# Score products in tiles of 64 rows by 64 columns, x1 handed over in two parts, and other places for TensorE's idle products

## The chip, the cores and the metric

The kernel runs on all 8 cores of one Trainium2 chip, as one program that every core executes on its own 64 of the 512 tokens; the cores exchange nothing. The metric is the device time in microseconds of the slowest core. The time before is 420.11 us, the median of three runs (418.07 to 442.25).

## What is computed

One layer of a decoder block. The change touches the differential attention (its scores), the first layer norm, and the first product behind it:

```python
    q = _partial_rope(q.reshape(bsz, seq, N_HEADS, 2, HEAD_DIM), cos, sin)
    k = _partial_rope(k.reshape(bsz, seq, N_HEADS, 2, HEAD_DIM), cos, sin)
    ...
    # differential attention, 8 heads, 2 components of 64 dimensions each
    s = jnp.einsum('bqhcd,bkhcd->bhcqk', q_blk, kf) * scale
    p = jax.nn.softmax(s, axis=-1)
    a = p[:, :, 0] - lam * p[:, :, 1]
    ...
    merged = g_conv * (y_conv @ w_conv_out[l]) + g_attn * (y_attn @ w_attn_out[l])
    x = _layernorm(ALPHA * x + merged @ w_o[l], ln1_g[l], ln1_b[l])          # this is x1
    # PEER: queries, scores against 2 x 128 keys, top 16, 128 experts a token
    q = (xc @ w_pq).reshape(PEER_CHUNK, PK_HEADS, 2, PK_HALF)
    ...
    u_sel = u_tab[e_idx]; v_sel = v_tab[e_idx]
    act = gelu(einsum('thkd,td->thk', u_sel, xc)); w = g * act
    x = _layernorm(ALPHA * x + einsum('thk,thkd->td', w, v_sel), ln2_g[l], ln2_b[l])
```

## The kernel before

**Two stages.** In the first, weights arrive as 112 panels of 128 x 1024 float32 (512 KB each) in a ring of 24 slots (`Ring`, lines 146 to 189), and TensorE multiplies them one after another in a fixed order, `ORDER` (line 70). SP issues the loads; each load into a used slot waits for TensorE's count `used`. In the second, GpSimd gathers 128 expert rows (64 of `u_tab`, 64 of `v_tab`) of 512 KB each into the same ring by indirect DMAs (line 1034); the first of them needs the first picked experts, which need `x1`. Each engine runs its own list of instructions in the order in which the code writes it; semaphores hold them together, and nothing is scheduled by a tool.

**The start.** `key(0)` (line 429) is the key product of head 0 for all 512 tokens: 24 products of 128x512, in four waves of two chunks of x, each wave with its high, low-weight and low-x part. ScalarE makes `x_hi` (line 667), VectorE `x_lo` (line 764), GpSimd `wk_lo` (line 400), each as its panel lands. Ahead of it TensorE multiplies zeros, 9 products of `keep_clock` (line 465) on `qT`, which VectorE has cleared (line 755). `spread_rows` (lines 415 to 421) copies the positions and the lambda vectors to all partitions by two products with one row of ones; it stands inside `key(0)`, behind its first wave. VectorE needs its first result for the rotation tables (line 769), after the four `x_lo`.

**The scores.** `score(pair)` (line 495) makes the scores of two heads and two components: 4 products, each with 64 columns of `qT` as weights and 512 columns of `kT`. `qT[:, component]` has all 128 partitions, of which the 64 of the other component are zero, so that each product goes over 128 rows. The two heads of a pair write to the two halves of the PSUM partitions, the components to two banks. `score(0)` and `score(1)` stand together behind `key(5)`, `score(2)` and `score(3)` behind the second part of the convolution.

**x1.** Behind the product with `w_o`, TensorE repeats the norm's gain and shift over the partitions (line 216), multiplies one idle product (line 621), averages the moments (line 238) and multiplies five idle products (line 623). VectorE subtracts, scales, and writes `x1` in one operation of 512 columns (line 261). TensorE transposes it by four products (line 281), ScalarE copies them out in two (lines 1111 and 1112), and `queries(0)` (line 1042) multiplies with the chunks 0 to 3 once the first copy is there and 4 to 7 after the second. Then come a copy, two transposes, a copy and `score(0)` of the PEER part (line 1054), and `pick(0, 0)` on VectorE, behind which the gathers begin.

## Time and profile before

| | |
|---|---|
| three runs | 442.25, 418.07, 420.11 us |
| the profiled execution | 417.97 us; its slowest core's span 416.2 us |
| spans of the 8 cores | 408.5 to 416.2 us |
| TensorE, matmuls | 280.7 us busy, 67% of the span |
| VectorE | 208.9 us, 50% |
| GpSimd | 175.1 us, 42% |
| ScalarE | 64.7 us, 16% |
| DMA | 128.57 MB, 309 GB/s on the mean |
| chain that ended last | PE 48%, DMA 22%, issue 11%, DVE 10%, POOL 5% |

Core 4 is the slowest core, and rows without a core's name are of core 4. Times in a row are microseconds from the start of that core's span. PE is TensorE, PEld its weight loads, DVE VectorE, ACT ScalarE, POOL GpSimd, SP SyncE. A float32 product stands in the records as two, one behind the other on its tile; the tile is given as rows*columns of the array (128*64).

### The profile page before, as it was taken

How to read it: one execution, taken by the hardware profiler on the slowest of the kernel's cores; microseconds unless marked ns; L12 is line 12 of the kernel's file. 1: busy time of each engine (PE TensorE's matmuls, PEld its weight loads, DVE VectorE, ACT ScalarE, POOL GpSimd, SP SyncE). 2: the span in 40 equal slices, each digit the busy share in tenths (PEclk: the TensorE clock that was granted, in tenths of full speed). 3: DMA queues.
4: the chain of work that ended last, by engine and by line, in shares of the span. 5: the costliest groups of instructions: out<-in, count | busy, mean ns of one | idle time of the engine just before them, and what ended most of it. 6: DMA issues, size and time to landing. Idle time of an engine off the chain costs nothing.

```text
span 416.2 us, 5101 instructions; the slowest of 8 cores (408.5 to 416.2 us)
## 1 busy us (share of the span) xinstructions
PE 280.7 (67%) x1998; PEld 173.6 (42%) x1998; DVE 208.9 (50%) x480; ACT 64.7 (16%) x108; POOL 175.1 (42%) x149
## 2 busy tenths in 40 slices
PE   7999999999999999988414185507730076300673
PEld 5685747878348875365201052404310032100331
DVE  3698996643110321228359973779147710387103
ACT  4333043422212220111114110001100000000000
POOL 4263140450000000003758876677567765666420
PEclk9899999999899999989955586857995579855898
DMA  7999999999999879993999899999999999999981
GB/s 191 308 341 339 335 335 350 339 323 357 303 367 349 304 309 336 349 328 96 337 329 314 236 288 313 345 322 347 316 341 322 320 319 328 305 309 352 322 296 38
DMA packets 29154, 128.57 MB, mean 309 GB/s; under 512 B 4025, under 2 KB 4669, under 8 KB 22218
## 3 DMA queue, kind: packets, MB, share of 16 engines
q0 software_dynamic: 18592, 67.14, 49.7%
q1 hardware_dynamic: 10240, 60.90, 43.0%
q8 instruction: 16, 0.26, 0.2%
q10 hardware_dynamic: 298, 0.20, 0.2%
q14 instruction: 8, 0.07, 0.0%
HBM read 127.96 MB, written 0.26 MB: 308 GB/s over the span
## 4 chain that ended last, share of the span: by engine, by line
PE 48%; DMA 22%; issue 11%; DVE 10%; POOL 5%; another core or an unknown queue 2%; ACT 0%; POOLq 0%; DVEq 0%; SPq 0%
DMA ring<-in_v_tab,expert 15%; PE proj L184 13%; PE scores L454 8%; DMA ring<-in_u_tab,expert 6%; PE scores L1099 6%; PE scores L557 5%; POOL ring L1034 5%; DVE ring L1218 4%; PE proj L481 4%; PE proj L454 3%; PE turn L491 2%; PE scores L505 2%; PE proj L574 2%; DMA ring<-in_panels 2%
## 5 line engine op out<-in xcount | busy, mean ns | idle before, releaser
L1099 PE MATMUL scores<-ring,diagonal 128*64 128x256 f32 x512 | 77.5, 432 | 108.5 <-DVE diagonal L1229 87.4
L1034 POOL DMA_INDIRECT ring<-in_u_tab,expert x64 | 65.8, 1028 | 134.2 <-DVE expert L1203 103.5
L1218 DVE SCALAR_TENSOR_TENSOR ring<-ring,x_both 128x1024 f32<-128x1024 f32 x64 | 77.2, 1225 | 65.1 <-DMA ring<-in_u_tab,expert 38.9
L1099 PEld LDWEIGHTS scores<-ring,diagonal 128*64 128x64 f32 x512 | 40.9, 153 | 146.2 <-DVE diagonal L1229 74.4
L1034 POOL DMA_INDIRECT ring<-in_v_tab,expert x64 | 74.9, 1171 | 36.6 <-issue 21.4
L400 POOL TENSOR_TENSOR wk_lo<-ring,wk_hi 128x1024 fp32r<-128x1024 f32 x8 | 20.8, 2604 | 35.0 <-ACT wk_hi L634 35.0
L184 PE MATMUL proj<-ring,own 128*64 128x512 f32 x128 | 30.0, 622 | 0.0
L1145 ACT ACTIVATE weight<-dots 128x16 f32<-128x16 f32 x4 | 0.9, 216 | 131.4 <-DVE ring L1218 131.4
L408 POOL TENSOR_TENSOR rows_lo<-ring,rows_hi 128x1024 fp32r<-128x1024 f32 x4 | 10.4, 2647 | 18.4 <-ACT rows_hi L660 18.4
L184 PEld LDWEIGHTS proj<-ring,own 128*64 128x64 f32 x128 | 9.3, 143 | 18.6 <-issue 18.6
L481 PE MATMUL proj<-ring,own 128*64 128x128 f32 x256 | 15.1, 274 | 0.0
L184 PE MATMUL proj<-ring,x1T 128*64 128x256 f32 x128 | 14.5, 380 | 0.5 <-issue 0.5
L481 PEld LDWEIGHTS proj<-ring,own 128*64 128x64 f32 x256 | 14.1, 137 | 1.3 <-issue 1.3
L454 PE MATMUL scores<-x_hi,wk_hi 128*128 128x512 f32 x48 | 13.4, 412 | 0.3 <-ACT x_hi L667 0.3
L454 PE MATMUL scores<-x_hi,wk_lo 128*128 128x512 f32 x48 | 13.2, 408 | 0.5 <-POOL wk_lo L400 0.5
L454 PE MATMUL scores<-x_lo,wk_hi 128*128 128x512 f32 x48 | 12.9, 402 | 0.4 <-DVE x_lo L764 0.4
L1244 DVE SCALAR_TENSOR_TENSOR x<-x,scores 128x256 f32<-128x256 f32 x2 | 0.8, 421 | 23.4 <-PE scores L1099 23.4
L1066 PE MATMUL scores<-sub_keys,pqT 128*64 128x128 f32 x32 | 3.6, 360 | 12.9 <-ACT pqT L1122 10.2
L794 DVE TENSOR_TENSOR kT<-kT,k_partner 128x512 f32<-128x512 f32 x8 | 11.8, 1476 | 0.3
L184 PEld LDWEIGHTS proj<-ring,x1T 128*64 128x64 f32 x128 | 9.4, 137 | 4.7 <-issue 0.9
L900 DVE TENSOR_TENSOR conv<-zT,conv_w 128x512 f32<-128x512 f32 x2 | 1.4, 692 | 19.6 <-ACT zT L718 19.6
L454 PEld LDWEIGHTS scores<-x_hi,wk_lo 128*128 128x128 f32 x48 | 9.5, 199 | 2.9 <-POOL wk_lo L400 0.9
(224 smaller groups left out, 406.2 us busy)
## 6 DMA issues: line engine op xcount, KB each, us to landing
ring<-in_panels SPq DMA_DIRECT2D x53, 1024.0 KB, 19.6
ring<-in_panels SPq DMA_DIRECT2D x6, 512.0 KB, 9.9
sub_keys<-in_sub_keys_columns SPq DMA_DIRECT2D x1, 1024.0 KB, 5.2
ring<-in_u_tab,expert POOLq DMA_INDIRECT x64
ring<-in_v_tab,expert POOLq DMA_INDIRECT x64
own<-in_own_columns SPq DMA_DIRECT2D x1, 256.0 KB, 16.3
mask<-in_mask SPq DMA_DIRECT2D x1, 256.0 KB, 24.4
x<-in_own_rows SPq DMA_DIRECT2D x1, 256.0 KB, 21.0
```

The lines of the kernel that those rows point to most:

```text
L184: last = self.nc.tensor.matmul(out[OWN * half:OWN * half + OWN], left(c), panel[:, HALF * half + columns.start:HALF * half + columns.stop] ...
L400: self.nc.gpsimd.tensor_tensor(self.wk_lo[:, head % 2], ring.panel(pool, FIRST[f"k{head}"]), self.wk_hi[:, head % 2].bitcast(F32), ALU.sub ...
L408: self.nc.gpsimd.tensor_tensor(self.rows_lo[:, n], ring.panel(pool, FIRST["x_rows"] + n), self.rows_hi[:, n].bitcast(F32), ALU.subtract).t ...
L454: last = nc.tensor.matmul(out, by[:, P * c:P * c + P], x[:, c], start=(at == 0), stop=(at == len(order) - 1))
L481: nc.tensor.matmul(out[OWN * parity:OWN * parity + OWN, at], self.own[:, k], panel[:, P * k:P * k + P], start=(k == 0), stop=(k == DT - 1))
L491: last = nc.tensor.matmul(halo[TILE * tile:TILE * tile + TILE, at], self.halo_tile[:, k], panel[:, P * k:P * k + P], start=(k == 0), stop= ...
L505: last = nc.tensor.matmul(scores[OWN * parity:OWN * parity + OWN, 2 * (pair % 2) + component], self.qT[:, component, j, OWN * half:OWN * h ...
L557: last = nc.tensor.matmul(scores[:, c % 4], rows[:, tile, P * c:P * c + P], probs[:, tile], start=(n == 0), stop=(n == len(passes) - 1))
L794: v_.tensor_tensor(self.kT[:, slot], self.kT[:, slot], self.k_partner[:], ALU.add).then_inc(self.k_ready, 1)
L1034: self.nc.gpsimd.indirect_dma_start(self.shared.ring.rows[:, self.slot(n)], None, self.a[("u_tab", "v_tab")[table]][0], bass.IndirectOffse ...
L1099: last = nc.tensor.matmul(self.sums[part][OWN * half:OWN * half + OWN], self.diagonal[:, fold % 2, k], rows[:, first:first + HALF // 2], s ...
L1218: v_.scalar_tensor_tensor(rows, rows, 1.0, self.x1_both[:], ALU.mult, ALU.mult, accum_out=self.dots[:, fold, k:k + 1]).then_inc(self.dotte ...
```

## The change

Four edits:

- **Scores.** `qT` loses its zero halves: it is `[P, PAIRS, P]` instead of `[P, 2, PAIRS, P]`, written by one copy of ScalarE instead of two, and cleared by a memset of 512 columns instead of 1024. A score product takes only the 64 partitions of its component, of `qT` and of `kT`, and so goes over 64 rows.
- **The start.** 7 idle products instead of 9, then `spread_rows`, then 3 idle products into a bank of `scores`; one more idle product before the third product of `key(0)` and one before its fifth.
- **x1.** No idle product ahead of the moments' average and 2 instead of 5 behind it. `x1` is written in two operations of 256 columns; each half is transposed by two products into a bank of its own and copied out by one operation of ScalarE.
- **queries.** `queries` takes the chunks in the order 0, 1, 4, 5 and then 2, 3, 6, 7, as the halves of `x1` give them.

```diff
+X1_HALVES = (WO_CHUNKS[:DT // 2], WO_CHUNKS[DT // 2:])
...
-                ("q_rot", [P, 4, 2 * PAIRS, HALF_ROT], F32), ("qT", [P, 2, PAIRS, P], F32),
+                ("q_rot", [P, 4, 2 * PAIRS, HALF_ROT], F32), ("qT", [P, PAIRS, P], F32),
...
-        def key(head, between=None, place=0):
+        def key(head, between=None, places=()):
...
-                if between and at == place:
+                if at in places:
                     between()
...
+                    dims = slice(HD * component, HD * component + HD)
                     last = nc.tensor.matmul(
                         scores[OWN * parity:OWN * parity + OWN, 2 * (pair % 2) + component],
-                        self.qT[:, component, j, OWN * half:OWN * half + OWN], self.kT[:, head % KEY_SLOTS], start=True, stop=True)
+                        self.qT[dims, j, OWN * half:OWN * half + OWN], self.kT[dims, head % KEY_SLOTS], start=True, stop=True)
...
         pe.wait_ge(self.qT_clear, 1)
-        keep_clock(turn["q"], self.qT[:, 0, 0:2].rearrange("p a n -> p (a n)"), 9)
-        key(0, spread_rows, 6)
+        idle = self.qT[:, 0:2].rearrange("p a n -> p (a n)")
+        keep_clock(turn["q"], idle, 7)
+        spread_rows()
+        keep_clock(scores[:, 3], idle, 3)
+        key(0, lambda: keep_clock(scores[:, 3], idle, 1), (2, 4))
...
-        keep_clock(scores[:, 0], merged, 1)
         self.norm.exchange(pe, shared.average, shared.turn.wait_free(pe, "moments1")[:, 0:2])
-        keep_clock(scores[:, 0], merged, 5)
+        keep_clock(scores[:, 0], merged, 2)
...
-        for component in range(2):
-            rows = slice(HD * component, HD * component + HD)
-            last = nc.scalar.activation(self.qT[rows, component], bank[rows].rearrange("p (j n) -> p j n", j=PAIRS),
-                                        ACT.Copy)
-        last.then_inc(turn.reading("q"), 1)
+        nc.scalar.activation(self.qT[:], bank.rearrange("p (j n) -> p j n", j=PAIRS), ACT.Copy).then_inc(turn.reading("q"), 1)
...
         self.norm.normalize(dve, chain, x1[:], turn["moments1"][:, 0:2],
-                            (turn.reading("moments1"), TURNS.index("moments1") // 2 + 1), shared.x1_ready)
+                            (turn.reading("moments1"), TURNS.index("moments1") // 2 + 1), shared.x1_ready, parts=2)
...
-                                   columns=slice(at, at + 2 * P), chunks=range(DT // 2 * half, DT // 2 * half + DT // 2))
+                                   columns=slice(at, at + 2 * P), chunks=X1_HALVES[half])
...
-        pe.wait_ge(shared.x1_ready, 1)
-        shared.turn_rows(nc, pe, "x1", lambda j: shared.x1[:, P * j:P * j + P])
+        halves = (scores[:, 1], shared.turn.wait_free(pe, "x1"))
+        for part, turned in enumerate((self.x1_half_turned, shared.turned)):
+            pe.wait_ge(shared.x1_ready, part + 1)
+            for j in range(2):
+                at = 2 * P * part + P * j
+                last = nc.tensor.transpose(halves[part][:, P * j:P * j + P], shared.x1[:, at:at + P], shared.identity[:])
+            last.then_inc(turned, 1)
...
+        x1T = self.x1T[:].rearrange("p (a j) c n -> p a j c n", a=2)
+
+        def half_out(part, bank):
+            return nc.scalar.activation(x1T[:, :, 2 * part:2 * part + 2, 0],
+                                        bank[:, 0:2 * P].rearrange("p (j a n) -> p a j n", j=2, a=2), ACT.Copy)
+
+        act.wait_ge(self.x1_half_turned, 1)
+        half_out(0, shared.scores[:, 1]).then_inc(self.x1T_half, 1)
+        half_out(1, shared.wait_turned(act, "x1")).then_inc(turn.reading("x1"), 1)
```

TensorE's program at its start, before: a row is a line of the code, the operation, what it writes and reads, its shape, the semaphores it waits for and how many follow alike.

```order
1 L468 MATMUL turn<-qT 128x256 [waits qT_clear]
2 L468 MATMUL turn<-qT 128x256 x8
3 L454 MATMUL scores<-x_hi,wk_hi 128x512 [waits x_hi_taken,wk_hi_taken]
4 L454 MATMUL scores<-x_hi,wk_hi 128x512 [waits x_hi_taken]
5 L454 MATMUL scores<-x_hi,wk_lo 128x512 [waits wk_lo_taken] x2
6 L454 MATMUL scores<-x_lo,wk_hi 128x512 [waits x_lo_taken] x2
7 L418 MATMUL turn<-k_partner,ones 128x512 [waits position_cast]
8 L420 MATMUL turn<-a_rows,ones 128x256 [waits lam_loaded]
```

And now:

```order
1 L469 MATMUL turn<-qT 128x256 [waits qT_clear]
2 L469 MATMUL turn<-qT 128x256 x6
3 L419 MATMUL turn<-k_partner,ones 128x512 [waits position_cast]
4 L421 MATMUL turn<-a_rows,ones 128x256 [waits lam_loaded]
5 L469 MATMUL scores<-qT 128x256 x3
6 L455 MATMUL scores<-x_hi,wk_hi 128x512 [waits x_hi_taken,wk_hi_taken]
7 L455 MATMUL scores<-x_hi,wk_hi 128x512 [waits x_hi_taken]
8 L469 MATMUL scores<-qT 128x256
9 L455 MATMUL scores<-x_hi,wk_lo 128x512 [waits wk_lo_taken] x2
10 L469 MATMUL scores<-qT 128x256
11 L455 MATMUL scores<-x_lo,wk_hi 128x512 [waits x_lo_taken] x2
```

The two products of `spread_rows`, the second with its wait for the loads of lambda, stand ahead of every key product now, and idle products stand where TensorE waits for the first wave.

TensorE's program between the product with `w_o` and the first queries, before:

```order
388 L216 MATMUL scores<-z_rows,choose 128x512 [waits ln1_loaded,x1_loaded]
389 L216 MATMUL scores<-z_rows,choose 128x512
390 L468 MATMUL scores<-mergedT 128x256
391 L238 MATMUL turn<-ln1_own,average 128x2 [waits ln1_moments_ready,turn_read0]
392 L468 MATMUL scores<-mergedT 128x256 x5
```

And now:

```order
391 L217 MATMUL scores<-z_rows,choose 128x512 [waits ln1_loaded,x1_loaded]
392 L217 MATMUL scores<-z_rows,choose 128x512
393 L239 MATMUL turn<-ln1_own,average 128x2 [waits ln1_moments_ready,turn_read0]
394 L469 MATMUL scores<-mergedT 128x256 x2
395 L1077 MATMUL scores<-identity,x1 128x128 [waits x1_ready,turn_read1]
396 L1077 MATMUL scores<-identity,x1 128x128
397 L1077 MATMUL turn<-identity,x1 128x128 [waits x1_ready]
398 L1077 MATMUL turn<-identity,x1 128x128
```

Four idle products are gone, and the four transposes, which stood together behind one wait for `x1`, are two pairs with a wait each.

## Rows read from the trace of the kernel before

**Rows 1.** Part 2 of the page: the DMA engines' busy tenths, 40 slices.

```profile
DMA  7999999999999879993999899999999999999981
```

**Rows 2.** Spans and mean granted clock of two cores.

```profile
core 1: 414.7 us, clock 0.832
core 4: 416.2 us, clock 0.844
```

**Rows 3.** TensorE's longest wait from 0 to 200 us: total, times, longest.

```profile
PE scores L1066 <- issue: 2.3, 1, 2.3
```

**Rows 4.** The chain that ended last: start, duration, what.

```profile
13.33 22.22 PE scores L454 x90
...
54.31 3.58 PE scores L505 x16
...
87.83 3.58 PE scores L505 x16
```

**Rows 5.** Timeline around scores 2 and 3: start, duration, engine, line, tile, shape, records.

```profile
82.23 3.71 PE L481 MATMUL proj<-ring,own 128*64 128x128 f32 x64
85.88 1.96 PE L491 MATMUL turn<-ring,halo_tile 128*32 128x128 f32 x64
87.76 3.65 PE L505 MATMUL scores<-kT,qT 128*64 128x512 f32 x16
```

**Rows 6.** Stretches: length, each engine's busy time, granted clock, DMA share, GB/s.

```profile
13.00:17.00 4.00, 4.00 (x12) 2.85 (x11) 1.23 (x1) 2.08 (x2) 0.00 (x0) 0.58 1.00 364
...
177.00:181.00 4.00, 4.00 (x13) 3.23 (x13) 1.95 (x5) 0.51 (x2) 0.00 (x0) 0.57 0.95 326
...
188.00:192.00 4.00, 4.00 (x37) 2.82 (x39) 3.65 (x22) 1.08 (x2) 0.00 (x0) 1.00 0.02 4
```

**Rows 7.** Timeline of core 4's first 20 us.

```profile
2.00 6.52 PE L468 MATMUL turn<-qT 128*128 128x256 f32 x18 [2.00 <-DVE qT L755]
...
11.77 1.12 PE L418 MATMUL turn<-k_partner,ones 1*128 1x512 f32 x2
...
12.74 0.59 PE L420 MATMUL turn<-a_rows,ones 1*128 1x256 f32 x2
...
17.07 1.23 DVE L764 TENSOR_TENSOR x_lo<-ring,x_hi 128x1024 fp32r<-128x1024 f32 x1 [0.41 <-ACT x_hi L667]
...
19.06 1.29 PE L454 MATMUL scores<-x_hi,wk_hi 128*128 128x512 f32 x5
```

**Rows 8.** Timeline of core 1: three places in its first 24 us, and line 216.

```profile
13.66 2.07 PE L418 MATMUL turn<-k_partner,ones 1*128 1x512 f32 x2
...
16.31 1.23 DVE L764 TENSOR_TENSOR x_lo<-ring,x_hi 128x1024 fp32r<-128x1024 f32 x1 [1.44 <-ACT x_hi L667]
...
23.52 0.85 PE L454 MATMUL scores<-x_hi,wk_hi 128*128 128x512 f32 x3
...
179.84 1.98 PE L216 MATMUL scores<-z_rows,choose 4*128 4x512 f32 x4
```

**Rows 9.** One stretch of core 1, columns as in the stretches above.

```profile
14.00:22.00 8.00, 8.00 (x17) 5.15 (x17) 6.36 (x9) 2.12 (x2) 2.42 (x1) 0.50 1.00 342
```

**Rows 10.** Timeline of core 4 from the norm to the first queries.

```profile
174.60 1.98 PE L216 MATMUL scores<-z_rows,choose 4*128 4x512 f32 x4
...
177.04 0.28 PE L238 MATMUL turn<-ln_own,average 128*128 128x2 f32 x2
...
177.19 4.09 PE L468 MATMUL scores<-mergedT 128*128 128x256 f32 x10
...
178.74 0.75 DVE L261 SCALAR_TENSOR_TENSOR x<-x,ln_root,ln_shift 128x512 f32<-128x512 f32 x1
...
181.11 0.60 PE L281 MATMUL turn<-identity,x 128*128 128x128 f32 x4
181.75 0.38 ACT L1111 ACTIVATE x1T<-turn 128x256 f32<-128x256 f32 x1 [3.58 <-PE turn L281]
...
182.23 3.67 PE L184 MATMUL proj<-ring,x1T 128*64 128x256 f32 x32 [0.52 <-issue]
```

**Rows 11.** DMA issues: KB each, median us to landing.

```profile
own_position<-in_own_position POOLq DMA_DIRECT2D x1, 0.5 KB, 8.7
```

More of the change, by code:

```diff
@@ L524, in tensor @@
         key(4)
-        key(5, turn_queries, 2 * DT)
+        key(5, turn_queries, (2 * DT,))
         score(0)
@@ L968, in __init__ @@
         self.gathered = [ctx.enter_context(nc.semaphore(f"gathered{n}")) for n in range(SLOTS)]
-        (self.keys_loaded, self.stack_loaded, self.pq_done, self.x1T_half, self.x1T_copied, self.x1_copied, self.x1_both_ready, self.q_scored,
+        (self.keys_loaded, self.stack_loaded, self.pq_done, self.x1_half_turned, self.x1T_half, self.x1T_copied, self.x1_copied, self.x1_both_ready, self.q_scored,
          self.s_ready, self.picked, self.top_ready, self.shares_done, self.dotted, self.gelu_done, self.weight_ready,
          self.added, self.first_summed, self.normed, self.stored, self.steps) = sems(
-            nc, ctx, "keys_loaded stack_loaded pq_done x1T_half x1T_copied x1_copied x1_both_ready q_scored "
+            nc, ctx, "keys_loaded stack_loaded pq_done x1_half_turned x1T_half x1T_copied x1_copied x1_both_ready q_scored "
             "s_ready picked top_ready shares_done dotted gelu_done weight_ready added first_summed normed stored peer_steps")
@@ L1002, in sync @@
         a, shared = self.a, self.shared
-        sp.wait_ge(shared.x1_ready, 1)
+        sp.wait_ge(shared.x1_ready, 2)
         self.norm.load(sp, self.norm_rows, a["ln2_g"], a["ln2_b"])
@@ L1109, in scalar @@
         proj, turn = shared.proj, shared.turn
-        bank = shared.wait_turned(act, "x1").rearrange("p (j a n) -> p j a n", j=4, a=2)
-        nc.scalar.activation(self.x1T[:, 0:4, 0], bank[:, :, 0], ACT.Copy).then_inc(self.x1T_half, 1)
-        nc.scalar.activation(self.x1T[:, 4:8, 0], bank[:, :, 1], ACT.Copy).then_inc(turn.reading("x1"), 1)
+        x1T = self.x1T[:].rearrange("p (a j) c n -> p a j c n", a=2)
[5 more added lines that the diff above has]
+        half_out(1, shared.wait_turned(act, "x1")).then_inc(turn.reading("x1"), 1)
         for fold in range(FOLDS):
```

## Prediction

> **What bounds the kernel now.** I read the page first. Its DMA row is near full in all slices but one, the nineteenth, where the panels are all loaded and no gather has begun [rows 1]. That cuts the kernel in two stages. In the first TensorE sets the pace and not the DMAs: in 200 us it waits 2.3 us at the longest [rows 3], while the chain of waits runs through its products one after another [rows 4]. Whatever shortens a stretch of TensorE's work before the first picked expert therefore starts the gathers sooner; they cannot use the gap in which the DMA engines are busy 0.02 of the time [rows 6]. In the second stage the gathers keep the DMA engines near full to the end [rows 1], so that an earlier start should come out as an earlier end, unless all cores together run into a limit of the memory (a rival below). The granted clock is the third view: it is at half in 3.4 of the 4 us from 13 to 17 and again from 177 to 181 (a mean of 0.58 and 0.57 between the two levels, 2.4 and 1.2 GHz) [rows 6]. The edits at the start and at x1 meet exactly these two stretches.
>
> The sum is made against the profiled execution, 417.97 us: a span of 416.2 on core 4 [rows 2] and 1.8 around it. The runs shown had 418.07 and 420.11 besides, so their median lies 2.1 above my base.
>
> **Scores.** Two calls of `score` together are 16 records in 3.58 us, and this stands in the chain twice [rows 4]. They have tiles of 128*64, two of which fit beside each other. Now each product has 64 rows, so four tiles (two components by two heads) touch different quarters of the array, different PSUM banks by component, different partitions by head. The trace has no tile of 64 rows. The nearest rows are a step from two column tiles to four: 64 records of 128 columns take 3.71 us at 128*64 and 1.96 at 128*32, a factor of 1.89 [rows 5]. With that factor 3.58 becomes 1.89, a gain of 1.7 a time and 3.4 in all. The bounds: nothing, if tiles of different rows don't overlap, and 3.6, if they overlap fully. I take 3.4, since the column tiles are the nearest row. What follows the scores on TensorE is products whose panels wait in the ring, so the gain isn't handed to a wait. The copy of `qT` in one operation and the smaller memset save some 0.5 us each on engines that TensorE's work covers, at nothing; without that cover they would be a gain, too.
>
> A rule speaks against this edit: the Trainium skill (TensorEngine Tiling (Array Packing), Key Properties) says that a change of the tiling mode drains TensorE. Here the change from 128*32 to 128*64 falls between 85.88 + 1.96 and 87.76, with no gap [rows 5]. By the rule each call would pay at its start and end; by the row four changes cost nothing that can be read.
>
> **The start.** On core 4 the last `x_lo` is ready at 17.07 + 1.23 = 18.30 and key 1 begins at 19.06 [rows 7]. The two products that need it take about 0.4 us (18 products and all of keys 1 to 3, 90 in all, take 22.22, so 0.25 each [rows 4]), and so no more than 0.3 us can be won there. On core 1 the last `x_lo` is ready at 17.54 and key 1 begins at 23.52 [rows 8]: up to 5.5 us can be won, since the clock was at 0.50 from 14 to 22 [rows 9] and the spread rows, 2.07 us for the first product alone at that clock instead of 1.12 [rows 7, 8], stood between the waves. What TensorE did before the clock fell: short products with waits between them, then the products with one row. The change takes these out of the waves and fills the waits.
>
> What it adds: 12 idle products instead of 9. At the 6.52 us that 9 took, from 2.00 on [rows 7], seven take 5.1; the memset is shorter, so they end near 6.7. The spread rows add 1.6 (11.77 to 13.3), three idle products about 1.3 at full clock. That is 9.6, before the second wave can start in any case. The two fillers of 0.43 stand in waits for `wk_lo` and `x_lo`. One wait is moved ahead of all: line 420 waits for the four loads of lambda, and behind it stand the idle and all key products. Their landing isn't in the rows. A load of like size, issued by GpSimd in the same 2 us, took 8.7 us to land [rows 11], so lambda may come as late as about 11 us. Then key 0 starts near 12.9 (0.59 for line 420, 1.3 for the idle products), and its 24 products of 0.25 and two fillers end by 19.8, 0.7 us after the 19.06. So the edit is worth from a loss of about 0.7 on core 4 to a gain of 5.5 on core 1. For the end it counts less than for core 1: that core begins line 216 at 179.84 and core 4 at 174.60, 5.2 us earlier [rows 8, 10], and yet core 1 ends 1.5 us before core 4 [rows 2]. I take 1.2, nearer to the slowest core's row than to the other.
>
> **x1.** Before, the idle product at the front ends when the moments are long ready; without it the average starts 0.5 us sooner than its 177.04. The write of `x1` then starts at 178.2 instead of 178.74, and its first half (between 0.38, half of 0.75, and 0.75; I take 0.45) is there at 178.7. Now five idle products, 10 records in 4.09 us, hold TensorE until 181.11; the transposes, 0.60 for four, and a copy of 0.38 bring the first query product to 182.23 [rows 10]. After: two transposes (0.3 to 0.5) and a copy of 0.38 bring it to about 179.9, 2.3 us sooner. The second half is there before the first four chunks are multiplied, and `queries` takes 0, 1, 4, 5 first for this. All panels involved have landed.
>
> But the clock. Before, TensorE was busy for the whole of 177 to 181, was at half clock for 3.4 us of it, and ran the 3.67 us of `queries(0)` [rows 10] at full clock. After, TensorE has about 1.2 us of idle products, a gap, 0.5 of transposes and 1.0 of products in the same stretch. On core 1 the clock stayed at half for over 8 us, although TensorE was busy through most of them [rows 9]. So I expect it to stay at half until about 184.3, a second stretch of 3.4 us: of the 3.67 us, 2.2 are then done in the 4.4 us until 184.3, and the rest ends at 185.8 instead of 182.23 + 3.67 = 185.9. With the copies in between I take 0.4 as the gain. The bounds: 2.3 if the clock comes back as before, and a loss of 1.3 if all of `queries(0)` is at half clock (179.9 + 7.34 = 187.2).
>
> The Trainium skill (TensorE: Matmul & The Clock Gate, Part 4) says of transposes that they don't count as busy for the clock gate. By it the stretch after the idle products counts as less busy still, and the sum for x1 would be between the gain of 0.4 and the loss of 1.3; the rows here can't show it, since idle products stood around the transposes.
>
> **The sum.** 417.97 - 3.4 (scores) - 1.2 (start) - 0.4 (x1) = 413.0 us, 1.2% under its own base and 1.7% under the median.
>
> **The rivals.**
> - *The clock comes back at x1, too.* For it: the idle products left are two and the products begin earlier. 417.97 - 3.4 - 1.2 - 2.3 = 411.1; with more of core 1's 5.5 in it, 409.5. 15%.
> - *The score tiles don't overlap over rows.* Then line 505 takes its 3.58 twice again, and the change gives 1.6 in all: 416.4. For it: the trace only has overlapping columns. 12%.
> - *The tiles exclude each other: the other side.* If a quarter tile's product has to end before the next begins, 16 records of 0.43 us (3.58 over 8 pairs) take 6.9 instead of 3.58, twice, which is 6.6 more: 417.97 + 6.6 - 1.6 = 423.0, slower than before, by 1.2%. It decides as soon as fewer than two tiles run at a time. Against it: in the same array two and four tiles do overlap [rows 5]. 5%.
> - *The gathers take it back.* Core 1's 5.2 us more and 1.5 us less at the end show that starts and ends are only loosely tied. If the cores, which now start the gathers closer together, slow each other, some 3.5 of the 5.0 are lost: 416.5. 10%.
> - *All of the first queries at half clock.* 413.0 + 1.7 = 414.7. 3%.
> - The forecast as summed: 55%, and its own range is 411 to 415.5.
>
> **How the numbers follow.** The predicted time is 413.0. The range goes from 409.5 (full clock at x1 and core 1's gain in the end) to 417.5 (only the start and a run like the slower ones before); outside lie the exclusion of tiles and the tails, not quite 2 in 10. Faster by over 2% is below 411.7 against the median and below 409.6 against the profiled run; the first rival and the lower edge of the forecast give 0.20. Slower by over 2% needs 8.4 us more, which only the exclusion of tiles with a lost clock reaches: 0.02. The rest, 0.78, is within 2%, about what a measurement of this kernel can tell from no change.
>
> **What would show it.** Right: two calls of the score line take under 2 us with four records starting together; key 1 starts by 19.5 us on all cores, and line 217 begins under 172 us on core 4; the first query product starts about 2.3 us sooner after line 217 than the 7.6 us of before, at a granted clock of 0.5, and ends 11 us after it. Wrong: score records in pairs (second rival) or singly (third); a granted clock of 1.0 under the first queries (first rival); line 217 earlier by 4 us or more on all cores and an end that isn't (fourth). What would upset the sum most is a new stretch at half clock somewhere in keys 1 to 3, where every microsecond of it costs half of one.

## The result, and the profile after

| | before | after |
|---|---|---|
| median of 19 runs, us | 419.87 | 417.32 |
| lowest, us | 417.50 | 415.45 |
| ratio, with its 95% interval | | 0.9946 (0.9926 to 0.9967) |
| profiled execution, us | 417.97 | 417.14 |
| span of its slowest core (core 4), us | 416.2 | 415.3 |

The change makes the kernel 0.54% faster, 2.3 us (1.4 to 3.1 by the interval), and so no change by the 2% bound. The ratio is not the quotient of the two medians, because it leaves out the executions in which the cores of a die ran at a lower granted clock, whatever the kernel (four of the changed kernel's 19). I had forecast 413.0, a gain of 5.0 us against the profiled run: less than half of it came. In the profiles I compare stretches, as means over the eight cores: key 1 starts at 19.14 instead of 20.66, line 217 (216 before) at 172.80 instead of 176.04, on core 4 at 173.71 instead of 174.60.

The scores did what was hoped. The timeline of core 4 around scores 2 and 3, after (start, duration, engine, line, tile, shape, records), answers to [rows 5]:

```profile
86.07 1.96 PE L492 MATMUL turn<-ring,halo_tile 128*32 128x128 f32 x64
87.96 1.95 PE L507 MATMUL scores<-kT,qT 64*64 64x512 f32 x16
89.83 4.05 PE L482 MATMUL proj<-ring,own 128*64 128x128 f32 x64
93.81 1.95 PE L492 MATMUL turn<-ring,halo_tile 128*32 128x128 f32 x64
95.69 0.98 PE L482 MATMUL proj<-ring,own 128*64 128x128 f32 x13
98.39 3.06 PE L482 MATMUL proj<-ring,own 128*64 128x128 f32 x51 [1.72 <-issue]
```

Sixteen records take 1.95 us instead of 3.65; they start in fours, the first four within 0.02 us. From the first of them to the first record behind them it is 1.88 us instead of 3.48, twice, so 3.2 us in all, and the neighbours with 128*32 and 128*64 tiles follow without a gap. But look further down: after 13 records of the last convolution part TensorE stands still for 1.72 us, and "issue" means that the profile has nothing it waited for. A stop of this kind is called a gap below. The waits of TensorE on core 4 from 20 to 172 us (in total, times, longest) name the same line; in [rows 3] the longest of all was elsewhere:

```profile
PE proj L482 <- issue: 2.6, 2, 1.7
PE turn L282 <- DVE q_rows L805: 0.3, 1, 0.3
```

The start, after. First core 3, its timeline and one stretch of it (columns as in [rows 6]), then the timeline of core 4; they answer to [rows 7]:

```profile
9.98 1.22 PE L421 MATMUL turn<-a_rows,ones 1*128 1x256 f32 x2 [2.29 <-DMA a_rows<-in_lambda_k]
11.12 2.93 PE L469 MATMUL scores<-qT 128*128 128x256 f32 x6
13.49 1.41 PE L455 MATMUL scores<-x_hi,wk_hi 128*128 128x512 f32 x2
```

```profile
11.00:14.50 3.50, 3.50 (x9) 2.74 (x9) 3.50 (x3) 1.78 (x2) 0.43 (x1) 0.50 0.97 276
```

```profile
9.22 0.69 PE L421 MATMUL turn<-a_rows,ones 1*128 1x256 f32 x2 [0.90 <-DMA a_rows<-in_lambda_k]
...
12.09 1.42 PE L455 MATMUL scores<-x_hi,wk_hi 128*128 128x512 f32 x2
...
19.24 1.98 PE L455 MATMUL scores<-x_hi,wk_hi 128*128 128x512 f32 x8
```

The wait for lambda is real, and on core 3 it is 2.29 us; the idle products behind it run at half clock (six records in 2.93 us, granted clock 0.50). Key 1 comes by 19.24 on six cores, but at 21.04 on core 3 and 20.87 on core 7.

x1 on core 4, after, as [rows 10], then the stretches of core 4 (columns as in [rows 6]):

```profile
173.71 1.98 PE L217 MATMUL scores<-z_rows,choose 4*128 4x512 f32 x4
...
175.99 1.11 PE L469 MATMUL scores<-mergedT 128*128 128x256 f32 x4
178.29 0.66 PE L1077 MATMUL scores<-identity,x 128*128 128x128 f32 x2 [1.20 <-DVE x L262]
178.75 0.63 PE L1077 MATMUL turn<-identity,x 128*128 128x128 f32 x2
179.47 5.94 PE L185 MATMUL proj<-ring,x1T 128*64 128x256 f32 x32
```

```profile
177.00:181.00 4.00, 2.71 (x13) 1.75 (x14) 1.91 (x6) 0.86 (x3) 0.00 (x0) 0.53 1.00 332
181.00:184.00 3.00, 3.00 (x17) 1.86 (x16) 0.00 (x0) 0.00 (x0) 0.00 (x0) 0.50 1.02 360
184.00:188.00 4.00, 3.01 (x28) 1.87 (x25) 0.39 (x2) 0.77 (x2) 0.00 (x0) 0.99 0.71 256
```

The first query product starts 5.76 us after the norm's first one instead of 7.63, and then the clock stays at half until 184.1: the 32 records take 5.94 us instead of 3.67. They end 11.70 us after line 217 began; before it was 11.30.

### The profile page after: what moved, and what is told of

It is laid out like the page before. It is cut to its first block, busy times and chain, and to the rows that moved or that the text cites. A ratio compares the mean times of both kernels' runs of the same rounds, so it can differ in the third digit from the quotient of the medians.

```text
span 415.3 us, 5097 instructions; the slowest of 8 cores (411.0 to 415.3 us)
## 1 busy us (share of the span) xinstructions
PE 279.6 (67%) x1996; PEld 174.9 (42%) x1996; DVE 209.1 (50%) x481; ACT 63.9 (15%) x107; POOL 173.3 (42%) x149
## 4 chain that ended last, share of the span: by engine, by line
PE 42%; DMA 21%; DVE 18%; issue 10%; POOL 3%; another core or an unknown queue 3%; ACT 1%; SPq 0%; DVEq 0%; POOLq 0%
PE proj L185 12%; PE scores L1104 10%; DMA ring<-in_u_tab,expert 10%; DMA ring<-in_v_tab,expert 9%; PE scores L562 5%; DVE ring L1229 5%; PE proj L482 4%; POOL ring L1034 3%; DMA ring<-in_panels 3%; PE scores L455 3%; PE turn L492 2%; PE proj L579 2%; PE turn L282 1%; DVE kT L794 1%
## 5 line engine op out<-in xcount | busy, mean ns | idle before, releaser
L1104 PE MATMUL scores<-ring,diagonal 128*64 128x256 f32 x512 | 80.0, 453 | 105.8 <-DVE diagonal L1240 62.8
L1104 PEld LDWEIGHTS scores<-ring,diagonal 128*64 128x64 f32 x512 | 43.6, 160 | 143.4 <-issue 65.1
L1034 POOL DMA_INDIRECT ring<-in_v_tab,expert x64 | 73.8, 1153 | 36.0 <-issue 18.2
L185 PE MATMUL proj<-ring,own 128*64 128x512 f32 x128 | 28.3, 595 | 0.0
L185 PE MATMUL proj<-ring,x1T 128*64 128x256 f32 x128 | 16.7, 423 | 0.1
L185 PEld LDWEIGHTS proj<-ring,x1T 128*64 128x64 f32 x128 | 10.3, 153 | 5.7 <-issue 2.3
L1255 DVE SCALAR_TENSOR_TENSOR x<-x,scores 128x256 f32<-128x256 f32 x2 | 0.8, 422 | 23.5 <-PE scores L1104 23.5
L764 DVE TENSOR_TENSOR x_lo<-ring,x_hi 128x1024 fp32r<-128x1024 f32 x4 | 5.9, 1483 | 8.9 <-ACT x_hi L671 8.9
## 6 DMA issues: line engine op xcount, KB each, us to landing
ring<-in_panels SPq DMA_DIRECT2D x53, 1024.0 KB, 20.7
```

The source lines that it names most:

```text
L185: last = self.nc.tensor.matmul(out[OWN * half:OWN * half + OWN], left(c), panel[:, HALF * half + columns.start:HALF * half + columns.stop] ...
L1034: self.nc.gpsimd.indirect_dma_start(self.shared.ring.rows[:, self.slot(n)], None, self.a[("u_tab", "v_tab")[table]][0], bass.IndirectOffse ...
L1104: last = nc.tensor.matmul(self.sums[part][OWN * half:OWN * half + OWN], self.diagonal[:, fold % 2, k], rows[:, first:first + HALF // 2], s ...
```

## The experiments

Each kernel ran beside the kernel before on its chip; the ratio is its time to that one's. "Key 1", "to the norm" (key 1 to the first product of line 216 or 217) and "queries" (from there to the start of the last record of `queries(0)`) are means over the eight cores of one profiled execution; "gaps" is TensorE's idle time at three places of the convolution, which are found by counting records, as told below. e10 ran once, so it has no ratio.

| kernel | ratio (95%) | key 1 | to the norm | queries | gaps |
|---|---|---|---|---|---|
| before | 1 | 20.66 | 155.4 | 10.92 | 0.47 |
| after | 0.9946 (0.9926 to 0.9967) | 19.14 | 153.7 | 10.87 | 1.66 |
| e1, scores only | 0.9950 (0.9922 to 0.9978) | 21.21 | 153.1 | 10.17 | 1.47 |
| e2, start only | 0.9982 (0.9955 to 1.0009) | 19.39 | 156.0 | 10.36 | 0.40 |
| e3, x1 only | 1.0030 (1.0008 to 1.0051) | 19.57 | 155.4 | 10.35 | 0.27 |
| e4, after, 3 idle | 0.9915 (0.9881 to 0.9950) | 19.55 | 153.8 | 10.10 | 1.35 |
| e5, after, fewer bytes | 0.9960 (0.9933 to 0.9987) | 19.17 | 154.5 | 10.61 | 1.91 |
| e6, before, fewer bytes | 1.0001 (0.9964 to 1.0038) | 20.49 | 154.9 | 9.98 | 0.05 |
| e7, 3 idle, lambda later | 0.9947 (0.9912 to 0.9982) | 19.04 | 153.6 | 9.47 | 1.33 |
| e8, after, 4 idle | 0.9918 (0.9892 to 0.9944) | 18.78 | 153.6 | 9.69 | 1.40 |
| e9, scores late | 0.9937 (0.9905 to 0.9968) | 18.84 | 153.4 | 10.70 | 1.45 |
| e10, half a halo | | 19.24 | 152.3 | 11.16 | 1.18 |
| e11, late, 4 idle | 0.9906 (0.9873 to 0.9939) | 19.71 | 154.1 | 9.65 | 1.46 |
| e12, e11, lambda later | 0.9906 (0.9870 to 0.9941) | 18.88 | 153.2 | 9.86 | 1.05 |

**The three parts apart.** e1 is the kernel before with the scores' edit alone:

```diff
+                    dims = slice(HD * component, HD * component + HD)
...
-                        self.qT[:, component, j, OWN * half:OWN * half + OWN], self.kT[:, head % KEY_SLOTS], start=True, stop=True)
+                        self.qT[dims, j, OWN * half:OWN * half + OWN], self.kT[dims, head % KEY_SLOTS], start=True, stop=True)
```

> Only the scores' edit (tiles of 64 rows, one copy of `qT`) in the kernel before. Theory A, the gain is lost in waits inside the first stage: 16 score records take 1.95 us instead of 3.58, twice (3.3 us in all), but part of it comes back ahead of line 216 as waits of the convolution's products for their panels and of the turn of the queries for `q_rows`. Line 216 then starts 1.5 to 2.5 us sooner as a mean over the cores (176.04 before, so 173.5 to 174.5), and the time is about 0.996 of before. Rival B, the first stage passes everything on: line 216 starts 3.3 us sooner (172.7) with no new wait, time 0.992 if the gathers pass it on, and 0.997 or more if it is they that take it back.

Measured: 0.995, 2.1 us. TensorE is freed of 3.2 us, the way to the norm is 2.2 shorter, and the gaps grow by 1.0: theory A in its size. What the gaps wait for is another matter, and comes below.

e2 is the start's edit alone:

```diff
-        keep_clock(turn["q"], self.qT[:, 0, 0:2].rearrange("p a n -> p (a n)"), 9)
-        key(0, spread_rows, 6)
+        keep_clock(turn["q"], idle, 7)
+        spread_rows()
+        keep_clock(scores[:, 3], idle, 3)
+        key(0, lambda: keep_clock(scores[:, 3], idle, 1), (2, 4))
```

> Only the start's edit in the kernel before. Theory A: key 1 starts at 19.2 as a mean over the cores instead of 20.66, with the cores that get the lambda rows late still at 20 to 21; line 216 starts 1 to 1.5 us sooner in the mean, and the spread over the cores (172.96 to 179.84 before) shrinks to under 4 us. The time is 0.998 of before (0.996 to 1.000), since the slowest core to end is none of those that gain. Rival B, the later stages pass the start on in full, the late cores' gains too: 0.995 or lower. Rival C, the wait for lambda costs more than the clock gives: 1.001 or more.

Measured: 0.9982, a gain of 0.8 us that the interval (1.9 gained to 0.4 lost) doesn't tell from none. Key 1 came at 18.55 to 19.55 on seven cores and at 22.07 on core 7.

e3 is the edit at x1 alone:

```diff
-        keep_clock(scores[:, 0], merged, 1)
...
-        keep_clock(scores[:, 0], merged, 5)
+        keep_clock(scores[:, 0], merged, 2)
```

and the two halves of `x1` and the new order of the chunks with it.

> Only the edit at x1 in the kernel before (two parts, two idle products instead of six). Theory A, a second stretch at half clock takes the gain: the first query product starts about 5.8 us after the norm's first product instead of 7.6, the 16 chunks' products take 5.6 to 6.0 us instead of 3.67 on nearly all cores and end 11.4 to 11.7 us after it against 11.3 before; time 1.000 (0.999 to 1.001). Rival B, the products are as I had summed: a gain of 0.4 to 2.3 us, 0.995 to 0.999.

Measured: 1.003, slower by 1.3 us (0.3 to 2.1). The second half-clock stretch was there on five of the eight cores (core 4: `queries(0)` in 6.04 us). What I had not counted on is the other side: the kernel before doesn't always have its first one. In its own profile all eight cores had it; with the six idle products kept, 4 of 8 had it in e1, 5 in e2 and 3 in e6. Core 0 of e1 ran the same ten records in 2.40 us instead of 4.09:

```profile
171.22 1.98 PE L216 MATMUL scores<-z_rows,choose 4*128 4x512 f32 x4
...
173.80 2.40 PE L468 MATMUL scores<-mergedT 128*128 128x256 f32 x10
176.16 0.66 PE L281 MATMUL turn<-identity,x 128*128 128x128 f32 x4
177.34 3.67 PE L184 MATMUL proj<-ring,x1T 128*64 128x256 f32 x32 [0.52 <-issue]
```

So, up to the first query product, six idle products cost 6.12 or 7.63 us and give the full clock from there on (32 records in 3.67 us on all 32 cores); two cost 5.76 and mostly leave half clock. The "queries" column averages 10.36 over the four profiles with six idle products (before, e1, e2, e6) and 10.74 over the five with two (after, e3, e5, e9, e10).

**Idle products at x1.** e4 and e8 are the changed kernel with three and four; this is e8's edit:

```diff
-        keep_clock(scores[:, 0], merged, 2)
+        keep_clock(scores[:, 0], merged, 4)
```

> The changed kernel with three idle products behind the average's product instead of two. Theory A, the low clock under the first queries is set off by the thinned idle work: with a third product TensorE is busy for more of the gap, the clock comes back after one stretch of 3.4 us on most cores, `queries(0)` takes about 3.7 to 4.4 us and ends 9.6 to 10.2 us after line 217 instead of 11.4 to 11.7. If the gathers pass this on, the time is 0.990 to 0.992 of before; if not, it is as the change's 0.9946. Rival B, the number of idle products does not decide it: two low stretches as before on most cores, end at 11.4 to 11.8, time 0.994 to 0.996.

> The changed kernel with four idle products behind the average's instead of two. With three, the low clock lasted for two stretches on three of eight cores and one on five; the products ended as `x1` came. Theory A: a fourth holds the transposes back by about 0.5 us, but the low clock is one stretch on all cores, so the first queries take 3.7 to 4.0 us everywhere and end 9.9 to 10.1 us after line 217; time 0.990 to 0.992. Rival B: the second stretch doesn't depend on the idle work, three cores or more still have it, and the time is that of the two-product kernel or above, 0.994 or more.

Measured: 0.9915 and 0.9918. With three, the first queries still lost the clock on three cores; with four their last record started 3.3 to 3.6 us after the first on all eight (5.1 us and more on seven with the change's two). Core 4 of e8:

```profile
176.30 3.55 PE L469 MATMUL scores<-mergedT 128*128 128x256 f32 x8
179.69 0.38 PE L1077 MATMUL scores<-identity,x 128*128 128x128 f32 x2
...
180.59 3.67 PE L185 MATMUL proj<-ring,x1T 128*64 128x256 f32 x32 [0.30 <-issue]
```

```profile
176.00:180.00 4.00, 4.00 (x13) 3.30 (x14) 2.08 (x6) 0.83 (x2) 0.00 (x0) 0.57 0.95 330
180.00:184.00 4.00, 3.70 (x35) 2.69 (x33) 0.43 (x2) 0.66 (x2) 0.00 (x0) 1.00 0.99 342
```

In the trace the idle work does something: with two more idle products than the change has, the last record of the first queries starts 1.2 us sooner behind line 217 (9.69 instead of 10.87). The ratio of e8 is lower than the change's by 0.3%, also 1.2 us, but the two intervals overlap, and e7 below, with three idle products, is at 0.9947. So the device time doesn't show the gain by itself.

**What holds the convolution's products.** My theory after comparing the traces was panels that come too late. e5 and e6 load six pairs of panels for half of their columns, so that TensorE multiplies stale numbers in the other half:

```diff
+        if PAIR_SLOTS <= pair < PAIR_SLOTS + 6:
+            sp.dma_start(self.rows[:, 2 * s:2 * s + 2, 0:HALF], self.panels[pair][:, :, 0:HALF]).then_inc(self.loaded[s], 16)
+            return
```

> The changed kernel, with six of the panel pairs that the ring loads (the 13th to the 18th: the last of `b`, `k6`, `k7` and the first convolution parts) loaded for half their columns only, 3 MB less a core; the other half of those panels holds stale numbers, so the output isn't the reference's. Theory A, what holds the convolution's products is the rate at which the panels come in: the waits of line 482 (1.2 to 2.6 us a core in the changed kernel, 1.6 in the mean) vanish, key 1 to line 217 takes 152.0 us in the mean instead of 153.7, and the time is 0.990 to 0.992 of before instead of 0.9946. Rival B, the load of a panel is held by something else (its slot, the queue): the waits stay above 1 us and the time is as the change's, 0.994 to 0.996.

> The same cut of six pairs of panels in the kernel before. Theory A: TensorE there waits for panels by only 0 to 1.3 us a core, 0.5 in the mean, so line 216 comes 0.5 to 0.7 us sooner after key 1 and the time is 0.998 to 0.999 of before; with the run of the changed kernel beside it, the change itself is then worth 3.0 to 3.5 us where panels don't hold it, and 2.2 where they do. Rival C, panels are no cause at all: both kernels keep their times, 1.000 here. Rival D, fewer bytes early free the DMA engines for everything and the first stage gets shorter in both by as much, over 2 us.

Theory A fell. In e5 a panel pair landed 16.0 us after its issue (median, core 4) instead of 20.7, and the gaps were 1.91 us instead of 1.66; neither kernel was faster for 3 MB less a core. In e6 the small gaps of before went away, which I can't explain further.

What does hold them shows when TensorE's records are counted from its first. Whatever gap a kernel has stands at one of three counts: behind 470 records, behind 597 (598 in e9, e11 and e12, where the late scores are moved) or behind 725, where in all kernels but these three it is the largest. (The expectations call this "ahead of the 725th product"; counted are records, and the one behind the gap is the 726th.) With the weight loads and TensorE's semaphore instructions counted too, one place is 256 instructions from the next, give or take one, on all cores of all kernels. Before, the record behind the last gap is the 20th of the last part; after, with six records more at the start, the 14th. So in the rows of before, core 5 (the worst of them), 19 records stand ahead of the gap where after had 13:

```profile
99.90 1.30 PE L481 MATMUL proj<-ring,own 128*64 128x128 f32 x19
102.52 2.73 PE L481 MATMUL proj<-ring,own 128*64 128x128 f32 x45 [1.32 <-issue]
```

And a packet of the instruction queue goes ahead of it, 16,384 bytes long. The DMA queues of core 4, after, from 89.5 to 96.0, then from 96.0 to 96.3 (packets, MB, share): the one instruction packet between 89.5 and 102.7 begins at 96.09, and the record behind the gap comes 2.30 later, at 98.39.

```profile
q1 hardware_dynamic: 277, 2.02, 101.0%
```

```profile
q1 hardware_dynamic: 9, 0.07, 67.8%
q8 instruction: 1, 0.02, 18.2%
```

Over all cores and kernels the gaps end 2.2 to 3.5 us after such a packet begins. Two kernels were made to break this. e10 leaves out half of the first part's halo products:

```diff
-            for k in range(DT):
+            steps = DT if part else DT // 2
+            for k in range(steps):
...
-                                            panel[:, P * k:P * k + P], start=(k == 0), stop=(k == DT - 1))
+                                            panel[:, P * k:P * k + P], start=(k == 0), stop=(k == steps - 1))
```

> The changed kernel with half of the halo products of the first convolution part left out (32 products and their 32 weight loads, about 1 us of TensorE; the halo of the first columns is wrong by it). Theory F (TensorE waits for instructions): the gap still stands ahead of the 725th product by count, which is now 32 products further on in the program: 45 records into the last part's own products instead of 13, on all cores. Rival B (something of the program: a panel, a semaphore, a bank): it stays 13 records into them. The time says nothing here.

It moved as said, on all eight cores, to behind the 45th record of the last part; core 4:

```profile
92.11 2.73 PE L482 MATMUL proj<-ring,own 128*64 128x128 f32 x45
97.10 2.20 PE L482 MATMUL proj<-ring,own 128*64 128x128 f32 x19 [2.27 <-issue]
```

The gap goes with the count of instructions and not with a place in the program, a packet of instructions lands ahead of it, and the profile has no semaphore for it: TensorE waits for its own instructions. e9 moves the late scores:

```diff
-        score(2)
-        score(3)
         conv_part(2)
+        score(2)
+        score(3)
         conv_part(3)
```

> The changed kernel with the second two calls of `score` behind the third convolution part instead of ahead of it. What I hold now (theory F): the gap in the convolution's products is TensorE waiting for its own instructions. In all ten kernels so far it stands ahead of the same product by count, the 725th of TensorE, though that is the 20th product of the last convolution part in the kernel before and the 14th in the changed one, and it ends 2.2 to 2.9 us after a 16 KB packet of the instruction queue begins; no panel is asked for there. Long products ahead of the place let the instruction side get ahead, and the scores were such. By F, with the scores directly ahead of the last part the gap shrinks from 1.46 us (mean over cores) to 0.5 or less, key 1 to line 217 takes 152.7 us instead of 153.7, and the time is 0.3% under the change's 0.9946. Rival B (a panel or another load holds it): the gap stays at 1.2 to 1.7. Rival C: the probabilities, scored 6 us later, hold their turn behind the last part, and nothing is won; they took 5.0 us from the first scores to `diff_ready`, and the last part takes 6.0, so I expect none.

Half right. Behind 725 records the gap shrank from 1.46 to 0.48 us, but the one a block of 256 instructions earlier grew from 0.10 to 0.95, where the scores had stood and no longer did; core 4:

```profile
87.87 1.96 PE L482 MATMUL proj<-ring,own 128*64 128x128 f32 x30
91.72 2.18 PE L482 MATMUL proj<-ring,own 128*64 128x128 f32 x34 [1.89 <-issue]
93.83 1.95 PE L492 MATMUL turn<-ring,halo_tile 128*32 128x128 f32 x64
95.71 1.95 PE L507 MATMUL scores<-kT,qT 64*64 64x512 f32 x16
```

The sum nearly stays (1.45 against 1.66), and so does the time (0.9937 against 0.9946). Through the four convolution parts the instruction packets come 7.1 us apart in the median (6.4 to 7.9 in nine of ten cases), while a part with its 256 instructions takes 5.5 where nothing holds it (91.24 to 96.72 in the last rows of before, below): the slow scores had filled part of the difference, and wherever they go, one block goes short. That the packets' pace is a limit, and not only a sign of TensorE's own, is my reading; shown is that the gap goes with the count of instructions.

The Trainium skill (Runtime: NRT & Kernel Launch, Instruction fetch mechanics) says that an engine's instructions are refilled in blocks of 16 KiB, which are 256 instructions, and that crossing a block is mostly hidden. The trace agrees with the block; on the hiding it differs, with 1.46 us at one crossing, and the measurement decides.

**The best kernels.** e7, e11 and e12 take the lambda product out of the way (e7, e12) and join the pieces:

```diff
             nc.tensor.matmul(turn["probs0"], self.ones[:], self.position_row, start=True, stop=True).then_inc(self.rows_spread, 1)
+
+        def spread_lambda():
             pe.wait_ge(self.lam_loaded, 64)
...
         key(0, lambda: keep_clock(scores[:, 3], idle, 1), (2, 4))
+        spread_lambda()
```

> The changed kernel with three idle products behind the average's, and with the product of the lambda rows (line 421 and its wait) taken from ahead of the idle products to behind key 0, where its rows have long landed; VectorE asks for it only after two keys are rotated. Theory A: no core waits 1 to 2.3 us for lambda, key 1 starts by 19.0 us on all cores, 18.3 in the mean instead of 19.3, and the time is 0.5 to 1 us under that of three idle products alone (0.9915): 0.989 to 0.9905. Rival B: TensorE reaches key 0 sooner and then waits for `x_lo` in more places, the clock falls in the waves as before the change, and nothing or less is left: 0.9915 or more. Rival C: the panels hold what the start wins, key 1 earlier by 1 and line 217 not.

> The late scores and four idle products at x1 together. Four idle products alone gave 0.9918 (ends 410.7 in the mean over cores against 411.9 for the change). By theory F about 1 us more goes to the first stage, and since each of the first-stage gains so far came out at the end by 0.7 to 0.9 of its size, 0.989 to 0.990, mean end 409.9. Rival: the gathers take what comes on top, 0.9918.

> As the run before it, with the product of the lambda rows behind key 0. With three idle products that step moved nothing (mean end 410.5 with and without; key 1 at 19.04 against 19.15): key 0 began at 9.3 to 10.6 on all cores and no core had a low clock there, but its products then waited for `x_hi`, whose columns were landing. So I expect no more than 0.2 us here: 0.989 to 0.990. Rival: without the low clock at the start the slowest cores gain, 0.987 or less.

e7 missed theory A. The waits for lambda are gone and core 3 has full clock from 5 to 20 us, but key 1 comes at 19.04 in the mean as against 19.14, and the ratio, 0.9947, isn't under e4's 0.9915. Key 0's products now wait for `x_hi`, on core 7 for 1.70 us. The stretch of core 3, then a row of core 7:

```profile
5.00:20.00 15.00, 14.86 (x55) 9.68 (x54) 9.35 (x9) 7.41 (x7) 5.56 (x3) 1.00 1.01 323
```

```profile
16.08 0.73 PE L457 MATMUL scores<-x_hi,wk_hi 128*128 128x512 f32 x2 [1.70 <-ACT x_hi L674]
```

e11 and e12 are both at 0.9906, 3.9 us under before and about 1.7 under the change; their intervals overlap those of e4, e8 and the change, so that the times don't show what the late scores and lambda add, nor, by themselves, the idle products' part. The traces show it: the queries take 9.65 and 9.86 us instead of 10.87.

## Why the prediction missed

**Scores, -3.4.** On TensorE it was 3.2: four quarter tiles overlap as the column tiles do (a factor of 1.85 where 1.89 was forecast), and four changes of tile cost nothing that can be read. The step that failed is the next sentence, "What follows the scores on TensorE is products whose panels wait in the ring, so the gain isn't handed to a wait". The panels do wait there, but the instructions don't: alone the edit gives 2.1 us (0.9 to 3.3), and the gaps take 1.0. In the change itself they grow from 0.47 to 1.66 us, which takes 1.2 of the 3.2; on core 4 they are 2.6 us, more than line 217 was late there (173.71 where under 172 was forecast). One row of my own trace hinted at it, and I passed it by. On core 4 of before the last part's own products took 3.97 us where those of the part ahead took 3.66:

```profile
91.24 3.66 PE L481 MATMUL proj<-ring,own 128*64 128x128 f32 x64
...
96.72 3.97 PE L481 MATMUL proj<-ring,own 128*64 128x128 f32 x64
```

**Start, -1.2.** Alone 0.8, inside its uncertainty. Late cores gained as said (core 1: key 1 at 19.24 instead of 23.52), but the price of the lambda wait, 0.7 at most, was mis-sized: on core 3, with a wait of 2.29 us and half clock behind it, key 1 came at 21.04 instead of 18.08. Taking the wait away (e7) moved the mean of key 1 by 0.1 only, as the products then wait for `x_hi`. I hadn't named this bound. It isn't a fixed time: key 1 stood at 16.2 to 23.5 us on the cores of these kernels.

**x1, -0.4.** A second half-clock stretch came as described and ended at 184.1, where 184.3 was forecast. But core 4 lost 0.4 instead of gaining it, inside the bounds. The working itself gave 0.1 (185.9 less 185.8), and the rest of the 0.4 had no figure. Then the first query product came 1.87 us sooner behind the norm's first, not 2.3. A wait was missing from the sum: the average's product did come 0.4 us sooner, but VectorE, which had waited for it before, now waited for ScalarE's copy of the norm's shift. First the row of core 4 before, then those after; all eight cores have the same:

```profile
177.43 0.16 DVE L252 TENSOR_TENSOR ln_spread<-ln_own,turn 128x1 f32<-128x1 f32 x1 [0.92 <-PE turn L238]
```

```profile
175.77 0.35 PE L239 MATMUL turn<-ln_own,average 128*128 128x2 f32 x2
176.35 0.15 DVE L253 TENSOR_TENSOR ln_spread<-ln_own,turn 128x1 f32<-128x1 f32 x1 [0.73 <-ACT ln_shift L222]
177.66 0.88 DVE L262 SCALAR_TENSOR_TENSOR x<-x,ln_root,ln_shift 128x256 f32<-128x256 f32 x2
```

The write of `x1` so began 3.95 us behind line 217's start instead of 4.14, 0.2 us sooner where the sum had 0.5.

The larger miss is in the base. I took the one profiled case of before, a half-clock stretch on every core, for the rule; in 12 of 32 core records with six idle products it is absent. Alone the edit costs 1.3 us (0.3 to 2.1 by its interval), of which the mean of the queries explains 0.4. The cores' ends, too, came 0.4 us later in the mean over the runs of e3; why the slowest core lost more stays open.

**The sum.** The single edits give -2.1, -0.8 and +1.3: -1.6, against -2.3 measured (-3.1 to -1.4). Against the forecast's -3.4, -1.2 and -0.4 the largest miss is thus x1's, 1.7 us, then the scores', 1.3, each with an interval of about 1 us to either side. Of the 4.3 us between 413.0 and 417.32, 1.9 lie in the base: the profiled 417.97 is a low run of a kernel whose median is 419.87. That 417.32 falls just inside the stated range, under 417.5, is owed to that wide upper edge and not to the mechanism. No rival had the mechanism: the one on the gathers (a gain of 1.5 us) was nearer in size, by another cause, and its sign, line 217 earlier by 4 us on all cores, didn't come (3.2 in the mean, 0.9 on core 4).

What the gathers did with the earlier start is only partly shown. In the profiles the first gather is issued 6.9 us behind the last record of `queries(0)` in every kernel, and so at 190.54 us instead of 193.84 in the mean: 3.3 of the 5.0 us were there at that point. From there to the end it took 222.2 us instead of 219.2, but over the 14 profiled kernels this varies from 219.2 to 222.2, so one profile of each can't tell whether the gathers took something back. In e1 the cores' ends came 2.0 us earlier in the mean over the runs compared, for a way to the norm shortened by 2.2, so that there the gathers passed most of it on.

**Open.** Why the instruction packets of TensorE come no sooner was not tried. Nor was an order in which the dense convolution parts alternate with keys, whose products are long.

## What to carry to other kernels

Before a faster product is priced, look at how many instructions TensorE issues around it: in a stretch of 256 instructions in 5.5 us, time taken from a long product can come back as a gap at a block of its instruction stream (1.0 of 3.2 us here), and a group of records that is 0.3 us longer than its twins can be the sign of it. Count the records ahead of an "issue" gap; if it stands at the same count in kernels with different code ahead of it, it isn't data. When a product is made to come sooner, ask what its reader waits for next; here it was ScalarE's copy, and half of the 0.4 us was lost to it. And a base with a clock stretch in it should be read in all eight cores and in more than one execution before its loss or gain is priced.

## What was unexpected of the hardware

- A wait for instructions in straight-line code: up to 2.5 us on a core (core 6 of e1), always within 2.2 to 3.5 us of the start of a packet of the instruction queue, itself mostly about 1 us long.
- The clock under the same idle products: ten records in 2.40 us or up to 4.09, differing between cores of one execution. With two idle products the first queries took over 5 us from first to last record on 32 of 40 core records, with four (e8, e11, e12) on none of 24, 4.4 at most.
- Sixteen records (eight float32 products) of 512 columns take 1.95 us in 64*64 tiles where 128*64 took 3.58 to 3.65, with other tile shapes on both sides and no gap between them.
